# The order in which a mixture-of-experts layer visits its 32 experts, turned round

### What is the reference?

```python
logits = x @ w_router + b_router
top_logit, top_idx = lax.top_k(logits, 4)
gate = softmax(top_logit)
# for each expert e, on the tokens that chose it:
hb = xb @ w_up[e] + b_up[e]                  # (1024 -> 2048)
h_glu, h_lin = split(hb)
h_glu, h_lin = minimum(h_glu, 7), clip(h_lin, -7, 7)
act = h_glu * sigmoid(1.702 * h_glu) * (h_lin + 1)
y = (act @ w_down[e] + b_down[e]) * gate     # (1024 -> 1024), summed per token
```

### What does the change do?

The rank is kept; `turn` becomes

```diff
-            rank = B[5][0:NE, 64:65]
-            V.tensor_scalar(turn[0:NE, 0:1], rank, 2.0, -1.0, ALU.mult, ALU.add)
-            V.tensor_scalar(turn[0:NE, 1:2], rank, -2.0, 2.0 * NE - 2.0, ALU.mult, ALU.add)
+            rank, early = B[5][0:NE, 64:65], cnt[0:NE, 7:8]
+            V.tensor_scalar(turn[0:NE, 0:1], rank, -2.0, 1.0, ALU.mult, ALU.add)
+            V.tensor_scalar(turn[0:NE, 1:2], rank, 2.0, -2.0 * NE + 2.0, ALU.mult, ALU.add)
+            V.tensor_scalar(early, rank, -1.5, 0.0, ALU.add, ALU.min)
             link(V.tensor_scalar(turn[0:NE, 2:3], rank, NE - 1.5, 2.0 * NE, ALU.is_gt, ALU.mult))
+            link(V.scalar_tensor_tensor(turn[0:NE, 2:3], early, 2.0 * NE, turn[0:NE, 2:3], ALU.mult, ALU.add))
             link(V.scalar_tensor_tensor(turn[0:NE, 3:4], turn[0:NE, 0:1], turn[0:NE, 1:2], turn[0:NE, 2:3],
-                                        ALU.min, ALU.add))
+                                        ALU.max, ALU.add))
```

### What does the profiler show before the change?

One profiled execution on the slowest core, in us unless ns is written; L12 is line 12 of the kernel. 1 busy time (PEld: TensorE's weight loads), 2 busy tenths in 40 slices (PEclk: granted clock), 3 DMA queues, 4 the chain that ended last, 5 costly groups with the idle time before them and its releaser, 6 DMA issues.

```text
span 1273.1 us, 28531 instructions
## 1 busy us (share of the span) xinstructions
PE 1142.4 (90%) x11141; PEld 514.7 (40%) x11142; DVE 503.3 (40%) x1249; ACT 201.7 (16%) x293; POOL 223.8 (18%) x381
## 2 busy tenths in 40 slices
PE   9999999999889998989999798989898989898763
PEld 5445555443433433434444333334343434343331
DVE  1393453673323333333333333323333323332237
ACT  2104321112111111111111111111111111111101
POOL 1000112001212121212222111112121212121103
PEclk9999999998999998989999999989898989898887
DMA  9309307669999999999999999999999999999995
GB/s 347 134 33 291 106 5 288 284 258 376 422 428 385 431 428 429 429 431 426 430 427 429 428 428 430 428 429 428 431 427 429 427 432 427 431 429 427 428 407 251
DMA packets 55253, 468.97 MB, mean 368 GB/s; under 512 B 8576, under 2 KB 25980, under 8 KB 40752
## 3 DMA queue, kind: packets, MB, share of 16 engines
q1 hardware_dynamic: 45608, 447.29, 84.2%
q0 software_dynamic: 7392, 16.42, 3.3%
q10 hardware_dynamic: 2216, 4.75, 1.0%
HBM read 447.43 MB, written 24.78 MB: 371 GB/s over the span
## 4 chain that ended last, share of the span: by engine, by line
PE 60%; DMA 34%; DVE 4%; issue 1%; SPq 1%; POOL 0%; ACT 0%; POOLq 0%; ACTq 0%; DVEq 0%
DMA W<-in_w_up_dram 32%; PE B L1632 28%; PE B L1317 11%; PE B L1649 11%; PE B L1472 4%; PE B L1351 2%; DMA W<-yrow 1%; DVE misc L1186 1%; DMA misc<-hsrow,idx_g 1%; SPq L342 1%; DVE W L1273 1%; DVE W L1278 0%; DVE W L1274 0%; PE B L1336 0%; PE B L1425 0%
## 5 line engine op out<-in xcount | busy, mean ns | idle before, releaser
L1632 PE MATMUL B<-W,misc 128*32 128x512 f32 x4992 | 592.2, 625 | 101.6 <-DMA W<-in_w_up_dram 75.4
L1632 PEld LDWEIGHTS B<-W,misc 128*32 128x32 f32 x4992 | 184.0, 115 | 463.3 <-issue 455.3
L1649 PE MATMUL B<-W,misc 128*32 128x256 f32 x4992 | 287.3, 381 | 4.4 <-issue 4.4
L1649 PEld LDWEIGHTS B<-W,misc 128*32 128x32 f32 x4992 | 181.9, 110 | 128.2 <-issue 50.8
L1186 DVE TENSOR_TENSOR misc<-B,misc 128x512 f32<-128x512 f32 x77 | 53.3, 692 | 312.4 <-PE B L1632 312.2
L722 ACT ACTIVATE misc<-misc 128x256 f32<-128x256 f32 x78 | 32.5, 416 | 807.5 <-DVE misc L1188 807.5
L1317 PE MATMUL B<-W 128*128 128x512 f32 x320 | 140.2, 593 | 0.0
L564 POOL DMA_INDIRECT yrow<-misc,idx_s x76 | 77.8, 1024 | 141.6 <-DVE misc L1206 141.6
L722 ACT ACT_TABLE_LOAD x78 | 100.1, 1283 | 5.8 <-DVE order_tab L1164 4.4
L551 POOL COPY idx_g<-idx_tab 128x1 uint32 (+1 forms) x77 | 14.1, 183 | 480.0 <-DVE misc L1224 470.1
L1204 DVE TENSOR_TENSOR misc<-B,misc 128x256 f32<-128x256 f32 x76 | 32.3, 425 | 166.6 <-POOL idx_s L560 166.6
(11 more groups left out here) (309 smaller groups left out, 546.4 us busy)
## 6 DMA issues: line engine op xcount, KB each, us to landing
W<-in_w_up_dram SPq DMA_DIRECT2D x56, 4096.0 KB, 32.2
W<-in_w_down_dram SPq DMA_DIRECT2D x28, 4096.0 KB, 30.0
W<-in_w_up_dram SPq DMA_DIRECT2D x16, 2048.0 KB, 15.6
W<-in_w_down_dram SPq DMA_DIRECT2D x8, 2048.0 KB, 18.1
W<-in_w_in_dram SPq DMA_DIRECT2D x5, 2048.0 KB, 16.6
yrow<-W SPq DMA_DIRECT2D x1, 8192.0 KB, 39.9
W<-yrow SPq DMA_DIRECT2D x4, 2048.0 KB, 19.4
W<-in_x_dram SPq DMA_DIRECT2D x8, 512.0 KB, 6.5
```

The costliest lines, as they stand in the source:

```text
L1632: ins = mm(B[0][BT * j:BT * (j + 1), :].rearrange("p (g n) -> p g n", g=2), xT[:, BT * k:BT * (k + 1)], up(par)[:, k, :, QC * j:QC * (j + 1)],
L1649: ins = mm(B[5][BT * j:BT * (j + 1), 0:QC], aT[:, BT * q:BT * (q + 1)], down(par)[:, q, QC * j:QC * (j + 1)], start=(q == 0), stop=(q == N ...
```

### How fast was the old version?

| | us |
|---|---|
| median of the runs | 1276.23 |
| the profiled execution's own time | 1274.91 |
| its span | 1273.1 |
| PE busy | 1142.4 (90% of the span) |
| DVE busy | 503.3 (40%) |
| HBM read, over the span | 447.43 MB, 371 GB/s with what is written |

### Did it help?

Run time stayed within half a per cent, up by 0.35%.

| | before | after |
|---|---|---|
| median of the runs on one chip, us | 1275.56 (7 runs, 1273.38 to 1276.55) | 1280.95 (7 runs, 1278.57 to 1282.09) |
| ratio, 95% interval | | 1.0035 [1.0022, 1.0048] |
| the profiled execution's own time, us | 1274.91 | 1282.09 |
| its span, us | 1273.1 | 1280.2 |

The account below looks back on a forecast made before the run. The weight stream was taken to bound the expert phase; -3.6 (front) + 7.4 (end) + 0 (tail) + 0.1 (`turn`) = +3.9 us on 1276.2 gave 1280.1 us, with a range of 1275.0 to 1283.0.

Parts of the forecast that it names:

- What bounds the kernel: Expert phase: bound by the weight stream, near 429 GB/s; order matters only where the stream runs dry.
- Step (1): Front, around 400 us: the gap behind the five-block expert at position 3 goes, -3.6 us.
- Step (2): End, position 29: the five-block expert delays the last expert's U1 and the stream runs dry, +7.4 us.
- Rival A: Last U1 into the empty queue: lands in 12.5 us or less; +0.9 to +2.4, about 1278.0 us; chance 0.14.
- Rival B: Position 29: PE's half up runs at full clock, saving 2.5 us; +1.4, 1277.6 us; chance 0.08.
- Rival C: End: the stream doesn't run dry, only the front's gain stays; 1272.7 us; chance 0.12.
- Rival D: Expert order: doesn't come out as said (`turn` ties or sign); only +0.1, 1276.3 us; chance 0.03.
- Step (3): Behind the last weights: `yrow` loads issued 1.4 us earlier against the landing, but still queue; 0 us taken.
- Step (4): Making `turn`: two more DVE instructions shift everything behind by 0 to 0.4 us; 0.1 taken.

Follow-up runs that it names:

- e1: The changed kernel again, nothing edited, for a second profile: 1281.08 us against 1276.72 for the kernel before, ratio 1.0038.
- e7: The changed kernel with the five-block expert alone put back to position 3: 1275.44 us against 1276.03 for the kernel before, ratio 0.9997.
- e3: The kernel before with expert 8's router bias lowered, so the heaviest expert has four blocks instead of five: ratio 0.9964 against the kernel before.
- e5: The kernel before with the five-block expert exchanged with the two-block one at position 29: 1281.79 us against 1276.03, ratio 1.0046.
- e4: The changed kernel with expert 8's router bias raised, so the heaviest expert has six blocks instead of five: ratio 1.0104 against the kernel before.
- e12: The changed kernel with 14 identity products between the halves of an expert's first up: 1278.89 us against 1275.56 for the kernel before, ratio 1.0025.
- e6: The kernel before with the five-block expert exchanged with the three-block one at position 15: 1278.56 us, ratio 1.0026 against the kernel before.
- e8: The changed kernel with every expert's weights loaded in pieces of 2 MB: 1281.75 us against 1276.03 for the kernel before, ratio 1.0055.
- e11: The kernel before with positions 4 and 5 also loaded in pieces of 2 MB: 1273.96 us against 1276.41, ratio 0.9981.
- e2: The changed kernel with expert 8's router bias lowered, so the heaviest expert has four blocks instead of five: ratio 0.9975 against the kernel before.
- e10: The changed kernel with expert 8 lowered to four blocks and a two-block expert exchanged into position 30: 1271.95 us against 1276.41 for the kernel before, ratio 0.9966.
- e9: The changed kernel with 32 identity products between the halves of an expert's first up: 1374.0 us against 1276.41 for the kernel before, ratio 1.0766.

### Why the prediction came out, step by step

**What bounds the kernel: right.** In after as in before the stream keeps 422 to 433 GB/s in every slice from the eleventh to the 38th in which it doesn't run dry, and in e1 to e7 the sign of the time follows the gaps.

**Step (1), the front: right.** The gap is gone, and no other one took its place. In the traces, PE's restart on U2 of position 29 lies at 1160.88 in after and at 1161.23 in before, 0.35 earlier, while PE's first up of the second expert began 3.6 us later (291.67 against 288.06): 4.0 us were won between them, where 3.6 were forecast. The two rows of before, then the one of after:

```profile
288.06 9.52 PE L1632 MATMUL B<-W,misc 128*32 128x512 f32 x64 [0.76 <-issue]
...
1161.23 6.40 PE L1632 MATMUL B<-W,misc 128*32 128x512 f32 x32 [4.57 <-DMA W<-in_w_up_dram]
...
291.67 9.96 PE L1634 MATMUL B<-W,misc 128*32 128x512 f32 x64 [1.04 <-issue]
```

e3 gives 4.6, with a block less.

**Step (2), the end: right in its place, its mechanism and its size.** Counted from that restart, the last up of the five-block expert was forecast at +40.3 and came at +39.6; U1 of the last expert was forecast at +44.2 and was issued at +43.8; D of position 30, which empties the queue, at +40.6, and landed 31.6 us behind its issue at 1169.99, at +40.7. The half up ran at the low clock (5.42 us, between 3.64 and the 6.10 of the earlier trace rows; the granted clock in that stretch was 0.65). The landing of D in after, and the window of that half up:

```profile
W<-in_w_down_dram SPq DMA_DIRECT2D x1, 4096.0 KB, 31.6
...
1160.88:1166.10 5.22, 5.22 (x32) 1.50 (x36) 0.00 (x0) 0.00 (x0) 0.00 (x0) 0.65 0.97 418
```

The DMA rows of after do not give the landing of the last U2; by the 19.2 us that the same transfer took in e5 it landed at 1209.39 + 19.2 = 1228.6, +67.7, and in after's packed trace, which has fifteen of the sixteen updates of its semaphore, the last came at 1228.7. In before that point, PE's start at 1221.95, was +60.7, so the loss is 7.0 us against 7.4. In e1 the last of fifteen came at 1228.2, +68.9 with the slower half up, so 8.2 us: the two traces of the new order lie on either side of the forecast. Four-block experts proved harmless: their restarts waited 3.5 to 6.3 us, and one window over 500 to 1180, which holds all three, has the full share and 429 GB/s in both kernels.

Rival A fell by the landing: 13.8 us behind the gap in e4, 13.9 in after. By the Trainium skill (DMA: Bandwidth & Descriptors, Anatomy of one DMA, given there for POOL's path) it is an estimated 11.6; the traces of e4 and after don't agree. Rival B fell by the 5.42 us, though e12 shows that its 2 us are there to be had. Rival C needed U1 at +38.6; it came at +43.8. Rival D fell by the place of the gap.

**Step (3), the tail: its sum held, its working failed.** I had PE reach half of the last up at about +67 and the `yrow` loads issued 7.7 us behind the landing of U2. PE instead stood for 6.76 us with nothing to wait for in the profile, then did the up partly at the low clock (8.95 us), and the loads were issued at 1242.00, 13.4 behind it. The forecast of the first sum, 22.4 us behind the landing, still came within half a microsecond (1251.46 - 1228.6 = 22.9), because the stream in front of the loads had meanwhile emptied: they landed 9.44 us after their issue instead of 13.3 (1244.37 less 1231.11). That the two misses cancelled is luck. In e1 that cover was thinner: DVE's sum with PE's part waited 1.27 us for PE, and from the first sum to the end of the span it is 29.9 us, against 28.7 in before and after.

**Step (4), `turn`: right.** From its first small instruction to the comparison behind the product DVE takes 1.37 us instead of 1.18, 0.2 more where 0.1 was taken and 0.4 was the bound.

The sum by these readings is -4.0 + 7.0 + 0.5 + 0.2 = +3.7; the runs say +4.5 with an interval from 2.8 to 6.1. What is between is not resolved. Two sums of the prediction are off in the last digit, without effect: rival A's low end is 2.4 - 1.4 = +1.0, and the chances add up to 0.27 within and 0.12 faster.

### What carries over to other kernels?

Where a stream of weights is the bound and buffers are two, balance per pair is not enough: an item is free of charge only while its work behind the last landing is shorter than what is still queued for the other buffer, here 40.6 us, which is four blocks and not five. Count, for the heaviest item alone, from the restart on its last piece to the issue that it holds up, and compare with the landing of the last transfer in the queue; moving the item moves the gap. Its size went with the pieces in which the weights came: 5.4 to 8.4 us idle with thirds of 4 MB (after, e1, e5, e6), 1.3 to 2.5 where pieces of 2 MB were used (before, e7, e8, e11). Smaller pieces for the few transfers around it take back a part (e11); for all transfers they gave no gain that these runs can tell (e8).

### What did the runs show of the hardware?

Pieces of 2 MB instead of 4 MB, at full DMA share in both, moved 426 instead of 429 GB/s (e8, from 500 to 860).

PE stood for 5.4 to 7.3 us with nothing to wait for. It did so ahead of the last expert's up where position 30 has one block (after, e1, e2, e4, and 7.34 in e8), so that the loop over further blocks is jumped over; where it has two, 0.39 to 0.51 us stand there (before, e5, e10). The jump alone doesn't make it: in e9 and e12 position 30 has one block too, and with the identity products in PE's code the pause is 1.18 and 0.71. The pause is no wait for weights or rows of x. PE's sequencer stands at the instructions that read the block table, ahead of every wait of the up (L1686 in after). In after it stands between these two, at the first of the two times that each is executed (how many, ns, start of the first and of the last in us):

```profile
L1686 PEldq FUSED_REGOPS  x2: 146/146/146, 1221.5 to 1228.4; - x2
L1686 PEldq SEQ_ASSERT  x2: 18/18/18, 1227.9 to 1228.6; - x2
```

In the packed traces of after, e1, e2, e4 and e8 a packet of 16 KB of the instruction queue ends 1.3 to 1.5 us before the sequencer goes on (in after from 1225.41 to 1226.40). That fits code that has to be fetched behind the jump; no run varied the fetch alone, so the cause is argued and not shown.
